# Order of the first two key blocks over the tiles of x at the start of an eight-core encoder layer

### What is the reference?

```python
h = rms_norm(x, norm_mix_g[layer])             # x: 1024 rows x 1024
proj = h @ w_in[layer]                         # diff q, k, v; sb q, k, v; two gates
y_diff = differential_attention(dq, dk, dv, rel_bias, lam, diff_subln_g[layer], lambda_init)
y_sb   = stick_breaking_attention(sq, sk, sv)
merged = (gates[:, :, 0] * (y_diff @ w_branch_diff[layer])
          + gates[:, :, 1] * (y_sb @ w_branch_sb[layer]))
x = x + merged @ w_out[layer]
h = rms_norm(x, norm_ffn_g[layer])
up = h @ w_ffn_up[layer]
a = causal_depthwise_conv(up[..., :D_FF], ffn_conv_w[layer], ffn_conv_b[layer])
x = x + (gelu(a) * up[..., D_FF:]) @ w_ffn_down[layer]
return rms_norm(x, norm_final_g)
```

### What was edited?

The first block runs through all 8 tiles, and then the second. `scales_on_rows` stands after 4 tiles of the second block, and `scales_by_key` after its last. The number of instructions and what they compute stay.

```diff
                     if n == 0:
 
-                        for j in range(KT + 2):
-                            if j >= 2:
-                                first_keys(1, j - 2)
-                            if j == KT - 1:
+                        for k in range(KT):
+                            first_keys(0, k)
+                        for k in range(KT):
+                            if k == KT // 2:
                                 scales_on_rows()
-                            if j == KT:
-                                scales_by_key()
-                            if j < KT:
-                                first_keys(0, j)
+                            first_keys(1, k)
+                        scales_by_key()
                         return
```

### What does the profiler show before the change?

How to read it: one execution, slowest core, us unless ns; L and a number is a source line. 1 busy time by engine, 2 the same in 40 slices (tenths; PEclk the granted TensorE clock), 3 DMA queues, 4 the chain that set the end, 5 groups by cost and what they waited for, 6 DMA issues and landing times.

```text
span 462.3 us, 8001 instructions; the slowest of 8 cores (458.1 to 462.3 us)
## 1 busy us (share of the span) xinstructions
PE 446.0 (96%) x3170; PEld 411.5 (89%) x3170; DVE 232.4 (50%) x553; ACT 182.6 (39%) x375; POOL 16.1 (3%) x26
## 2 busy tenths in 40 slices
PE   4999999999999999999999999999999999999993
PEld 4779997779988799988999999999999999999992
DVE  1975412573304534146765666752416656556554
ACT  3945131233222222435454553432145433443443
POOL 1051000000000002000000000000000000000001
PEclk9799999999999999999999999999999999999998
DMA  7971111213101100022130079976998899999401
GB/s 215 329 233 64 74 33 60 92 43 140 47 0 47 45 1 2 12 80 91 44 140 1 1 225 312 337 312 225 263 300 315 294 313 326 303 326 323 155 1 45
DMA packets 21044, 71.34 MB, mean 154 GB/s; under 512 B 2376, under 2 KB 3820, under 8 KB 21008
## 3 DMA queue, kind: packets, MB, share of 16 engines
q1 hardware_dynamic: 20864, 70.84, 46.3%
q10 hardware_dynamic: 144, 0.00, 0.0%
HBM read 70.31 MB, written 0.52 MB: 153 GB/s over the span
## 4 chain that ended last, share of the span: by engine, by line
PE 91%; DVE 3%; DMA 3%; ACT 1%; issue 1%; SPq 0%; ACTq 0%; DVEq 0%
PE PS L1235 20%; PE PS L1219 11%; PE PS L1260 9%; PE PS L1435 9%; PE PS L1448 8%; PE PS L1469 7%; PE PS L1186 5%; PE PS L1299 3%; PE PS L1414 3%; PE PS L1384 3%; DMA RA<-in_weights 3%; PE PS L1372 2%; PE PS L1355 2%; PE PS L1330 2%; PE PS L1399 2%; PE PS L1250 2%
## 5 line engine op out<-in xcount | busy, mean ns | idle before, releaser
L1235 PE MATMUL PS<-WA,HT 128*128 128x256 f32 x768 | 97.8, 286 | 0.0
L1235 PEld LDWEIGHTS PS<-WA,HT 128*128 128x128 f32 x768 | 93.9, 191 | 1.9 <-issue 1.4
L1219 PE MATMUL PS<-HT,WA 128*128 128x512 f32 x288 | 69.5, 394 | 0.0
L1219 PEld LDWEIGHTS PS<-HT,WA 128*128 128x128 f32 x288 | 53.1, 188 | 11.6 <-issue 0.7
L812 DVE TENSOR_TENSOR WA<-RA,WA 128x1024 fp32r<-128x1024 f32 x22 | 26.8, 1217 | 21.6 <-ACT WA L614 21.5
L1469 PE MATMUL PS<-WA,GH 128*128 128x512 f32 x132 | 35.6, 407 | 0.0
L614 ACT ACTIVATE WA<-RA 128x1024 fp32r<-128x1024 f32 x22 | 23.2, 1055 | 27.2 <-PE PS L1469 11.3
L1435 PEld LDWEIGHTS PS<-H,RBW 128*128 128x128 f32 x256 | 31.0, 190 | 1.3
L1186 PE MATMUL PS<-HT,WA 128*128 128x512 f32 x96 | 25.7, 431 | 5.8 <-DVE WA L812 5.8
L1435 PE MATMUL PS<-H,RBW 128*128 128x130 f32 x256 | 31.2, 274 | 0.0
L1448 PE MATMUL PS<-H,RBW 128*128 128x128 f32 x256 | 31.2, 275 | 0.0
(11 more groups left out here) (156 smaller groups left out, 659.4 us busy)
## 6 DMA issues: line engine op xcount, KB each, us to landing
RBW<-in_weights SPq DMA_DIRECT2D x72, 512.0 KB, 6.4
RA<-in_weights SPq DMA_DIRECT2D x50, 512.0 KB, 5.4
XT<-in_xt SPq DMA_DIRECT2D x8, 512.0 KB, 12.3
XO<-in_xt SPq DMA_DIRECT2D x1, 520.0 KB, 18.7
BT<-in_rel_win SPq DMA_DIRECT2D x1, 512.0 KB
GF<-in_norm_final_g SPq DMA_DIRECT2D x1, 512.0 KB, 8.4
out_y<-ZR SPq DMA_DIRECT2D x2, 256.0 KB, 2.2
packed<-in_packed SPq DMA_DIRECT2D x1, 190.0 KB, 16.3
```

Source lines behind the costliest of these rows:

```text
L1219: last = pe.matmul(bank(groups[g][4]), w[:, i, k, :], HT[:, j, k, c * 512:(c + 1) * 512], start=k == 0 and i == j, stop=k == KT - 1 and i ...
L1235: last = pe.matmul(PS[:, groups[g][4], x * 256:(x + 1) * 256], HT[:, j, 4 * kh + k, kt * P:(kt + 1) * P], w[:, i, k, :], start=kh == 0 and ...
```

### What were the times without the change?

| What | Value |
|---|---|
| time, median of 2 runs | 463.36 us (463.06 to 463.67) |
| the profiled execution's own time | 464.09 us |
| its span, core 7 | 462.3 us |
| TensorE busy | 446.0 us, 96% |
| VectorE busy | 232.4 us, 50% |
| ScalarE busy | 182.6 us, 39% |
| TensorE share of the chain that ended last | 91% |
| low parts of the last two tiles (VectorE L818), starts | 25.46 and 27.79 us |
| first matmul on the keys | 12.04 us |

### What did the forecast say?

TensorE was taken to bound this stretch and nearly all that follows. Moving the second block's 48 matmuls behind the last tile starts the query block 4.5 us later: 463.4 + 4.5, about 468.0 us, range 466.0 to 471.5 us.

### Did it help?

The edit cost 1.3% of the run time.

| What | Before | After |
|---|---|---|
| time, median of the runs made together | 463.67 us (463.06 to 464.34, 6 runs) | 469.48 us (469.03 to 470.08, 7 runs) |
| ratio | | 1.0126, 95% interval 1.0114 to 1.0139 |
| the profiled execution's own time and span | 464.09 and 462.3 us (core 7) | 468.91 and 467.2 us (core 0) |
| span, median of the 8 cores | 460.55 us | 466.25 us |

The change makes the kernel 5.8 us slower.
These rows of the profile after, of core 0, answer to the earlier trace rows: start, duration, engine and line.

A forecast was written before the change was run, and what follows sets the result against it.

The forecast's parts named there:

- TensorE bounds the stretch from 12 us on: From 12.04 us to the first query block at 40.32 us TensorE never idles, and it bounds nearly all that follows.
- 54 matmuls and two sums stand behind the last tile, and the query block comes at 44.8 us: Behind 29.06 us: 54 x 0.231 = 12.5 us of matmuls, sums of about 1.5 and 1.8 us; query block at 44.8.
- TensorE will stand idle for some 0.9 us of each later tile: While tiles arrive each 2.33 us, one block needs only 1.4 us per tile at full clock, leaving some 0.9 us idle.
- 4.5 us later than before: First query block starts at about 44.8 us instead of 40.3; this shift is added to the kernel's 463.4 us.
- The half clock of the start is hidden in the idle time: TensorE's half clock until about 18 us is absorbed by its idle time between tiles; no size of its own.
- The read-out of the keys has little or no wait on it from TensorE: After the key matmuls: RB comes about 3 us later, the read-out moves less than the query block, with little wait.
- Little absorbs the shift afterwards: Behind the query block: longest group of waits 1.6 us, TensorE 91% of the chain, weight slots freed by its own progress.
- The gaps might bring the clock back to half, for about 473 us: Last tile and second block's first 6 us at half clock, read-out slips: another 4 to 5 us; over 2% slower, chance 0.08.

### Why was the prediction right, and where its sum was short?

The main cause, outright: after the change TensorE has only 6 matmuls per arriving tile of x, 1.39 us of work for the 2.33 us until VectorE has prepared the next, and the rest is unused. For six tiles this is 6 x 0.94 = 5.6 us that the second block filled before; it comes back behind the last tile, where the distance from the start of the last low part to the first query block grew from 11.3 to 17.2 us in the median core, and the time grew by 5.8 us. What shows it: with TensorE made to wait for all tiles ahead of its first key matmul, the interleaved and the separate order both took 481.66 us. And with the second block 2, 4, 6 and 8 tiles behind, the distance is 11.3, 13.3, 15.2 and 17.2 us in the median core, 1.0 us for each tile further behind; both sums stand earlier in the first of the four kernels than in the others.

- "TensorE bounds the stretch from 12 us on": right for the core it was read from; in cores 0, 4 and 6 of before TensorE still waited 0.3 to 1.3 us for low parts before 17 us. Before, the chain that ended last is TensorE's from its first key matmul to the query block; after, it runs through VectorE until the last tile is ready.
- "54 matmuls and two sums stand behind the last tile, and the query block comes at 44.8 us", 17.0 us from the start of the last low part at 27.79: right, it was 17.2 us in every core.
- "TensorE will stand idle for some 0.9 us of each later tile": right as lost work, 2.33 - 1.39 = 0.94 us. In the timeline it is 0.67 us without a matmul, and six matmuls that take 1.66 us instead of 1.39.
- "4.5 us later than before": the term that was mis-sized. The work left behind the last tile before was read from one core, the slowest, 12.5 us. Its clock rose at about 18 us, among the latest, and it had the most work left. The median core had 11.3 us and four of the eight 11.1. The loss is 4.7 us in that core and 5.9 us in the median core, and the time grew by 5.8 us where 4.5 were forecast. That the time follows the median core and not this one is not shown: in the two profiled executions, 464.09 and 468.91 us, it grew by 4.8 us only.
- "The half clock of the start is hidden in the idle time": right. Before, the distance was 11.1 us in the core whose clock never fell and 12.0 to 12.5 us in the three whose clock rose after 17 us; after, it was 17.2 us in all, with clocks that never fell or rose as late as 17 us.
- "The read-out of the keys has little or no wait on it from TensorE": right for the change. With the row sums moved early, so that the read-out began 5.5 us sooner, the kernel took 470.25 us, no less than the change. It isn't free in general: with the second block only two tiles behind, as before, both sums placed later made the query block wait 0.45 us, the clock then fell to half for 3.3 us, and the end of the values came 2.1 us later.
- "Little absorbs the shift afterwards": right. The median span grew by 5.7 us and the distance to the query block by 5.9 us, and the waits of 1.6 us in the attention are unchanged. The part behind the values grew by 0.4 us in the mean of the cores, 396.8 to 397.2 us, about as much as the waits for two other groups of VectorE's work (0.4 to 0.8 us).
- "The gaps might bring the clock back to half, for about 473 us": did not happen. In the profile after the granted clock stayed at 1.00 from 18 us on in all cores, with 6 or 7 instructions per 2 us where a busy TensorE has 10 or 11. Elsewhere it did: with the second block two tiles behind and both sums later the clock fell behind a wait of 0.45 us and cost 1.6 us, and with the second block six tiles behind it fell between tiles in one core, at no cost.

The Trainium skill, Perfetto Trace Analysis, section Identifying the Most-Contended Engine, holds that matmul busy time is not a good measure of how close a kernel is to roofline, because pipelined matmuls look smaller in the trace, and names the busy share of the weight loads as a better one. This trace agrees: in core 1 from 18 to 28 us the matmuls that start fall from 46 to 26, by 43%; the matmul row falls from 10.00 to 6.88 us, by 31%, and the weight loads from 8.29 to 4.19 us, by 49%, which is nearer. The same page, section Optimization Strategy, says that interleaving stretches that different engines limit may improve performance; here undoing such an interleaving cost 5.8 us.

### What carries over to other kernels?

While an input arrives in tiles, give the engine that bounds the rest of the kernel at least as much work per tile as the time between tiles: work on a tile that is already there is free in that time and costs in full behind it. The loss is (time between tiles - work per tile) for each tile served short, and it counts from the first such tile, because leftover work before the change was made in the shared tiles and not stored at the start. A later read-out is free only while there is work to hide it behind: with the second block eight tiles behind it was hidden, with two it cost 2.1 us, of which 0.45 us were the wait and the rest the half clock that followed. Read the base of such a sum from all cores: here the slowest core of the profile had 12.5 us behind its last tile and the median core 11.3, and the forecast from the slowest was 1.3 us short.

### What did the runs show of the hardware?

In every core of the profile after, the granted clock held 1.00 (2.4 GHz) from 18 us on, although TensorE had a gap of 0.67 us in each 2.33 us, over some 10 us. In cores 2 and 5 it never left 1.00, through single gaps of 2.4 and 2.5 us too. The Trainium skill, TensorE: Matmul & The Clock Gate, section HAM oscillation, tells of a kernel whose clock falls back to half in each round of waiting for data. No core of the profile after shows that. With the second block six tiles behind it happened once, in core 1: the clock had risen, TensorE waited 1.79 us for the low part of a tile, and the clock fell again. Timeline, then stretches of 2 us:

```profile
17.07 6.33 PE L1186 MATMUL PS<-HT,WA 128*128 128x512 f32 x18 [1.79 <-DVE HT L818]
```

```profile
14.00:16.00 2.00, 1.28 (x6) 1.00 1.04 369
16.00:18.00 2.00, 0.93 (x3) 0.81 1.05 387
18.00:20.00 2.00, 2.00 (x6) 0.50 0.94 320
```

It cost nothing: the distance from the last low part to the query block was 15.2 us in this core as in the seven others. A shorter wait was followed by a fall too. With the second block two tiles behind and both sums later, TensorE did 16 matmuls of 128x1 and waited 0.45 us, and the clock fell to 0.50 about 1.2 us into the query block behind it, for 3.3 us, in both cores that had run at 1.00. The length of a gap alone does not decide, as 2.4 and 2.5 us left the clock at 1.00 in cores 2 and 5 of the profile after; what does is not shown.

The clock at the start also differed from core to core in the kernel before. In core 7 the key matmuls began at 0.50 (1.2 GHz) after 5.8 us without any, and the clock rose at 18 us. In core 0 they began at 1.00 after 1.9 us without any, and the clock fell to 0.50 at about 10 us and rose before 14 us. In core 4 they began after 3.1 us, and the clock never fell. Behind the wait for all tiles, over 20 us, the key matmuls began at 0.50 in both kernels. Cores whose clock rose later had more work left behind the last tile, 12.5 us in core 7 and 11.1 in cores 0 and 4; the moment at which the first weights and tiles arrived differed too.
